# Four output chunks side by side instead of two in the first pass over h

**Profiler page.** One profiled execution on the slowest core, in us unless ns is written; L12 is line 12 of the kernel. 1 busy time (PEld: TensorE's weight loads), 2 busy tenths in 40 slices (PEclk: granted clock), 3 DMA queues, 4 the chain that ended last, 5 costly groups with the idle time before them and its releaser, 6 DMA issues.

```text
span 2287.2 us, 26378 instructions
## 1 busy us (share of the span) xinstructions
PE 2101.5 (92%) x8916; PEld 1633.0 (71%) x8916; DVE 1155.6 (51%) x1648; ACT 508.5 (22%) x829; POOL 1122.6 (49%) x907
## 2 busy tenths in 40 slices
PE   4999867899999979999889999989998898999997
PEld 4888746688888857753768888876774476888886
DVE  5645435777776565467664444233575644223222
ACT  1201341232320023022032322012125522111100
POOL 2654004466667744630446666663450044666673
PEclk9999988899999989988889999998998999999999
DMA  7522013355555533520322222331120012222232
GB/s 272 170 88 75 1 46 120 129 183 183 183 175 195 187 127 117 195 74 1 129 92 93 99 92 92 101 120 55 56 92 1 0 56 74 92 92 97 96 101 73
DMA packets 66891, 241.59 MB, mean 106 GB/s; under 512 B 7688, under 2 KB 7944, under 8 KB 66704
## 3 DMA queue, kind: packets, MB, share of 16 engines
q1 hardware_dynamic: 65952, 239.47, 30.9%
q10 hardware_dynamic: 880, 1.31, 0.2%
HBM read 238.65 MB, written 2.10 MB: 105 GB/s over the span
## 4 chain that ended last, share of the span: by engine, by line
PE 83%; DVE 9%; ACT 5%; issue 2%; DMA 1%; DVEq 0%; ACTq 0%; SPq 0%
PE gemm L399 22%; PE gemm L400 21%; PE gemm L401 21%; DVE ada_acc L912 2%; PE gemm L448 2%; PE gemm L450 2%; PE gemm L449 2%; PE mix L422 1%; PE mix L591 1%; PE mix L832 1%; ACT b_z L1759 1%; PE gemm L704 1%; PE gemm L690 1%; PE mix L522 1%; DVE b_z L1434 1%
## 5 line engine op out<-in xcount | busy, mean ns | idle before, releaser
L383 POOL TENSOR_TENSOR w_lo<-w_raw,w_hi 128x1024 fp32r<-128x1024 f32 x302 | 740.5, 2452 | 25.2
L399 PE MATMUL gemm<-h_hi,w_hi 128*128 128x512 f32 x1680 | 682.4, 406 | 16.7 <-DVE h_lo L994 15.5
L400 PE MATMUL gemm<-h_lo,w_hi 128*128 128x512 f32 x1680 | 674.2, 401 | 0.0
L401 PE MATMUL gemm<-h_hi,w_lo 128*128 128x512 f32 x1680 | 673.7, 401 | 0.0
L380 POOL TENSOR_TENSOR pool_gate<-pool_gate 128x1 f32<-128x1 f32 x298 | 72.8, 244 | 1065.2 <-PE gemm L401 866.1
L399 PEld LDWEIGHTS gemm<-h_hi,w_hi 128*128 128x128 f32 x1680 | 323.7, 193 | 97.4 <-issue 20.4
L401 PEld LDWEIGHTS gemm<-h_hi,w_lo 128*128 128x128 f32 x1680 | 322.6, 192 | 81.2
L400 PEld LDWEIGHTS gemm<-h_lo,w_hi 128*128 128x128 f32 x1680 | 323.6, 193 | 76.8
L381 POOL TENSOR_SCALAR w_hi<-w_raw 128x1024 fp32r<-128x1024 f32 x302 | 321.4, 1064 | 42.7 <-DMA w_raw<-wstream 42.7
L912 DVE SCALAR_TENSOR_TENSOR ada_acc<-ada_raw,c_act,ada_acc 128x512 f32<-128x512 f32 x224 | 276.9, 1236 | 41.1 <-DMA ada_raw<-adastream 33.4
L399 PE MATMUL gemm<-p_hi,w_hi 128*128 128x512 f32 x528 | 210.3, 398 | 0.0
(11 more groups left out here) (293 smaller groups left out, 2043.1 us busy)
## 6 DMA issues: line engine op xcount, KB each, us to landing
w_raw<-wstream SPq DMA_DIRECT2D x302, 512.0 KB, 3.5
ada_raw<-adastream SPq DMA_DIRECT2D x128, 512.0 KB, 3.7
a_early<-adastream SPq DMA_DIRECT2D x16, 512.0 KB, 14.7
x_res<-x_in SPq DMA_DIRECT2D x1, 2048.0 KB, 9.8
out<-x_res SPq DMA_DIRECT2D x8, 256.0 KB, 2.2
work<-mask_in SPq DMA_DIRECT2D x1, 704.0 KB, 11.3
b_dist<-const_in ACTq DMA_DIRECT2D x1, 512.0 KB
cst<-const_in SPq DMA_DIRECT2D x1, 448.0 KB, 3.5
```

Of the source, the lines that this page charges most:

```text
L383: pool.tensor_tensor(wlo[s][:], raw[:, u % RAW, :], whi[s][:].bitcast(F32), ALU.subtract).then_inc(w_split, 1)
L399: pe.matmul(out_ap, w_h, r_h, start=first, stop=False)
L400: pe.matmul(out_ap, w_h, r_l, start=False, stop=False)
L401: return pe.matmul(out_ap, w_l, r_h, start=False, stop=last)
```

**Starting point.**

| | before |
|---|---|
| median of the runs | 2290.86 us |
| lowest | 2285.97 us |
| span of the profiled execution | 2287.2 us |
| TensorE (PE) busy | 2101.5 us, 92% |
| TensorE weight loads (PEld) busy | 1633.0 us, 71% |
| VectorE (DVE) busy | 1155.6 us, 51% |
| GpSimd (POOL) busy | 1122.6 us, 49% |
| ScalarE (ACT) busy | 508.5 us, 22% |
| mean granted TensorE clock | 0.948 |
| chain that ended last | PE 83%, DVE 9%, ACT 5%, issue 2%, DMA 1% |

**Computes.**

```python
# layers 0 and 1 (even_mixer, then odd_mixer)
mod = silu(c) @ ada_w[layer] + ada_b[layer]          # six vectors of 1024
h = modulate(x, norm_mix_g[layer], sh_m, sc_m)       # rmsnorm, scale, shift
x = x + g_m * mixer(h)                               # h @ w_in, mixer, @ w_out
h = modulate(x, norm_ffn_g[layer], sh_f, sc_f)
a, g = split(h @ ffn_w_in[layer])
x = x + g_f * ((gelu(causal_dwconv(a)) * g) @ ffn_w_out[layer])
...
# layer 2: rmsnorm between, an attention pair in place of the mixer,
# x = x + ga2 * ((silu(gate) * up) @ w_down)
```

**Change tried.**

`first_pair` becomes `first_tiles` with a count. It takes each h tile to `count` chunks before it takes the next one, and waits for a chunk's split weights at that chunk's first matmul instead of for both ahead of all. `tiles` calls it with four, and with two in `attn_out`; `idx_in` keeps two as well. By the code, four is used in `even_in`, `even_out`, `ffn0`, `odd_in`, `odd_out`, `ffn1` and `ffn2`.

```diff
-            def first_pair(phase, fill):
-
-                pe.wait_ge(w_split, N0[phase] + 2)
-                for u in range(2):
+            def first_tiles(phase, fill, count):
+
+                for u in range(count):
                     pe.wait_ge(gfree[u], G0[phase][u])
                 for k in range(KT):
                     pe.wait_ge(h_ready, KT * fill + k + 1)
-                    for u in range(2):
+                    for u in range(count):
+                        if k == 0:
+                            pe.wait_ge(w_split, N0[phase] + u + 1)
                         s = (N0[phase] + u) % SPL
                         mm = three(G[u][:], whi[s][:, k * P:(k + 1) * P], wlo[s][:, k * P:(k + 1) * P],
                                    Hhi[:, k, :], Hlo[:, k, :], k == 0, k == KT - 1)
...
                 if done == 0 and phase in FILL:
 
-                    first_pair(phase, FILL[phase])
-                    for u in (2, 3):
+                    wide = 2 if phase == "attn_out" else 4
+                    first_tiles(phase, FILL[phase], wide)
+                    for u in range(wide, 4):
                         tile_chunk(N0[phase] + u, (N0[phase] + u) % SPL, u, G0[phase][u])
                     if ada is not None:
                         mod_sum(ada)
...
-            first_pair("idx_in", FILL["idx_in"])
+            first_tiles("idx_in", FILL["idx_in"], 2)
```

**Outcome.** Slower: a run takes 2.4% more time than it did.

The changed kernel takes 2344.34 us (median of 4 runs, 2340.04 to 2346.22) against 2290.64 us before: ratio 1.0235, 95% interval 1.0221 to 1.0249. It is slower by about 54 us; 2338 us was forecast. One of the four runs of the kernel before took 5240.29 us, which nothing on record explains; the other three took 2285.97 to 2290.86 us.

A forecast was written before the change was run, and what follows sets the result against it. The prediction took TensorE, busy 92% of the span, to bound the kernel. It summed 2290.9 + 46 (waits at mod_sum) + 3 (weight splits) - 2 (wait for h) = 2338 us, range 2318 to 2353.

The forecast's parts named there:

- TensorE bounds the kernel; no product is added or removed.: Whole kernel: TensorE is busy 92% of the span; the change only moves when a phase's first four chunks end.
- The first chunk's eviction starts 14 groups of 0.70 us later, 9.8 us: First four chunks of a phase: the first ends at group 29 of 32 instead of 15 of 16, delaying its eviction 9.8 us.
- Five phases x 9.8 = 49, say 46 us.: mod_sum in even_out, ffn0, odd_in, odd_out and ffn1: each moves 9.8 us later, 49 us, taken as 46 us in all.
- The slack in the ffn phases: ffn0 and ffn1: a little slack there passes on less of the 9.8 us, so 46 us instead of 49.
- The split of chunk 4 costs 1.6 us each in even_in and ffn2.: Chunk 4's weight buffer comes free 2.1 us before TensorE wants it, the split takes about 3.7 us; 3 us in all.
- The wait for h can give 2 us.: TensorE's six waits for h, 15.5 us, mostly for the first tile, which stays; a gain of 2 us was counted.

**Why the forecast came near, and which of its terms missed.**

**The main cause.** With four chunks side by side all four end together, so the eviction of chunk 0 starts 8 to 10 us later, and VectorE has to do work that used to run under chunks 2 and 3 while TensorE stands still. TensorE waits for it right behind the four chunks, at `mod_sum`: that adds up VectorE's running sum of the modulation product (its ada work), which VectorE completes only after three residuals (or one pair's eviction). In five phases these waits grew by 47.6 us together. The two traces are 56.9 us apart, the medians 54 us (2290.64 to 2344.34 us, ratio 1.0235). Other kernels support it. With three chunks side by side, where chunk 0 ends half as much later, the waits grew by 23.0 us and the kernel took 2317.59 us, 1.0139 of before. With VectorE's ada work put ahead of the evictions, the cost of four chunks over two in ffn1 fell from 11.0 to 2.3 us.

**"TensorE bounds the kernel; no product is added or removed."** Right: 8916 matmuls in both, busy 2101.5 and 2107.2 us.

**"The first chunk's eviction starts 14 groups of 0.70 us later, 9.8 us"** (a group is the three matmuls of one h tile). Right in the waits, which grew by 8.9 to 9.9 us. Counted from the first matmul of even_out its first residual came only 8.3 us later, as those matmuls happened to run at the higher clock, of which below.

**"Five phases x 9.8 = 49, say 46 us."** Right: 47.6 us. The slack in the ffn phases that I took off did not exist; a wait that is already there (1.84 us in ffn0) means that VectorE's chain ends last, and then all of its delay is passed on.

**"The split of chunk 4 costs 1.6 us each in even_in and ffn2."** This term was right in its sum: the waits were 0.99 and 1.76 us, 2.75 instead of 3. But even_in with its mixer got 5.0 us longer, ffn2 2.7 us. With four chunks in these two phases alone the kernel was about 6 us slower (ratio 1.0026). In even_in the late split also holds the load queue, in which ada loads stand between weight loads: after the change no load was issued from 69.4 to 82.56 us, where four had been issued from 73.30 to 79.87 us before. VectorE's first ada operation of the next group came at 87.39 us instead of 82.66 us, after this wait in the changed kernel:

```profile
87.39 0.49 DVE L912 TENSOR_SCALAR ada_acc<-ada_raw,c_act 128x512 f32<-128x512 f32 x1 [5.49 <-DMA ada_raw<-adastream]
```

By the next mod_sum (at 104.39 us before, at 105.34 us after) some 1.2 us are lost; most of the rest comes up inside the mixer, at a lower granted clock. The same eight matmuls there, before and after, behind the same wait of 0.69 us:

```profile
320.89 2.42 PE L551 MATMUL mix<-e_pt 128*128 128x512 f32 x8 [0.69 <-ACT e_pt L1557]
```

```profile
322.53 4.49 PE L553 MATMUL mix<-e_pt 128*128 128x512 f32 x8 [0.69 <-ACT e_pt L1559]
```

The granted clock was 1.00 from 320.9 to 323.3 us before and 0.50 from 322.55 to 326.65 us after, which is 2.1 us. In every trace with four chunks in even_in this group took 4.3 to 4.5 us, and in every other one, that with three chunks too, 2.42 us. Why the low clock fell on this group is not shown.

**"The wait for h can give 2 us."** Missed: it gave nothing (15.5 to 16.1 us). The six waits are for the first tile of a phase, which an order over more chunks cannot shorten. The steps behind it never waited, since a pair already used 1.40 us for each tile and VectorE made one in 1.32 us.

**A term that was absent.** The sum had nothing for TensorE's clock. The same 8916 matmuls were busy 5.7 us longer, and the mean granted clock was 0.937 instead of 0.948. A longer wait can cost clock: in ffn0 the wait at mod_sum was 1.84 us before and the granted clock stayed at 1.00; after the change it was 11.46 us and the matmuls behind it ran at 0.50. Stretches behind that mod_sum, of the kernel before and of the changed one (us, busy of PE, PEld, DVE, ACT, POOL, granted clock, DMA share, GB/s):

```profile
452.00:455.80 3.80, 3.80 (x19) 3.11 (x19) 1.92 (x4) 1.26 (x2) 3.02 (x3) 1.00 0.77 277
```

```profile
475.70:479.50 3.80, 3.80 (x10) 3.03 (x11) 2.08 (x3) 1.26 (x2) 3.58 (x3) 0.50 0.63 245
```

Ten matmuls instead of nineteen in 3.8 us: that is 1.2 instead of 2.4 GHz. With the matmuls of mod_sum itself (1.86 instead of 1.05 us) about 2.9 us are lost until the clock is back, which brings ffn0 from 9.6 to nearly its 12.7 us. In even_out the opposite happened to fall out: the phase's first matmuls ran at full clock after the change (0.23 us apart) and at half before (0.43 us apart), so its wait grew by 9.9 us and the phase by only 8.5 us. The Trainium skill ("TensorE: Matmul & The Clock Gate", "Part 1: The HAM clock gate") says that the array's default is 1.2 GHz, that activity releases it, and that idleness brings it back; the two levels in these rows agree.

Together, between the two traces: 47.6 us instead of 46 for the five waits, 2.8 instead of 3 for the split, 0.6 instead of -2 for h, and 5.7 us of busy time at a lower clock, for which the sum had nothing. The mechanism stood; the gain at h that did not come and the clock are the main part of the distance between 2338 and 2344 us. That the sum came so near is also owed to the medians, which are 3 us less apart than the two traces.

What was believed too simply afterwards was that mod_sum alone is to blame, and that without its wait four chunks would cost 3 to 6 us. When VectorE did its ada work ahead of the evictions, four chunks were still 33.8 us slower than two (2314.61 and 2280.84 us), and with ada operations of one column instead of 512 they were 31.5 us slower (2277.16 and 2245.62 us). With these thin operations the late evictions of even_out ended up in front of the norm, where TensorE waited 11.39 instead of 3.91 us, and TensorE waited another 5.5 us in all for the weight split or the bank of the fifth chunk in five phases. What these kernels suggest is that a chain of evictions and loads without slack between two points at which TensorE needs it pays for a late start at whichever of them comes next.

**What to carry to other kernels.**

Interleaving all four chunks of a group over k delays the first finished chunk from group 15 to group 29 of 32, and with it everything that eviction, buffer release and loads hide under the remaining chunks. Before widening such a loop, look for the next point at which the matmul engine waits on the evicting engine: if a wait stands there already, nearly the whole delay is lost, here close to (number of groups later) x 0.70 us for each phase: the waits grew by 4.2 to 4.8 us with three chunks (7 groups) and by 8.9 to 9.9 us with four (14 groups). Waits that are all for the first tile of a phase are no sign that widening would help: here they did not shrink (15.5 and 16.1 us). That it pays where inputs arrive slower than the narrow loop uses them is likely, and no run here tests it.

**What the runs showed of the hardware.**

VectorE's add of squares, which has two SBUF inputs, waits for GpSimd's split of the weights. The same add of squares took 2.35 us at 381.53 and 0.78 us at 387.96 in the changed kernel; GpSimd's timeline there:

```profile
380.98 2.36 POOL L383 TENSOR_TENSOR w_lo<-w_raw,w_hi 128x1024 fp32r<-128x1024 f32 x1
...
385.54 2.66 POOL L383 TENSOR_TENSOR w_lo<-w_raw,w_hi 128x1024 fp32r<-128x1024 f32 x1
```

The slow add starts 0.55 us after the first of these splits and ends at 383.88, 0.54 us after its end (383.34). The quick one starts 0.24 us before the end of the second (388.20) and ends at 388.74, again 0.54 us after it. So the duration tells how much of the split was still to run, and not what the add costs. All 48 adds of this line in the changed kernel fit: 44 had a GpSimd instruction of the split running when they started and ended 0.54 to 0.56 us after its end (they took 0.77 to 2.79 us), the other four took 0.69 us. The Trainium skill ("SBUF — State Buffer", "SBUF: two separate sides") says that VectorE, with two SBUF inputs, and a GpSimd operation that reads SBUF contend for a shared port pair, an exclusive lock that the first takes for its whole instruction, so that the other blocks; these ends agree with it. For this change it matters little: the chain to mod_sum took 18.1 us before and 18.2 us after.
